# x blocks 2 and 3 in the memory of the first query quarter, bounds and own norms by products, output weights in halves, and the second chunk's block work kept together

## What was changed

The x blocks had two buffers (`x2`); now blocks 2 and 3 lie in `wq_a_mem`, the memory of the first query quarter, and their loads wait for nothing. That quarter is loaded only after the fourth block's products. Loads are in another order, and `w_out` comes in two halves. The bounds `lb` are worked out on 4 columns per partition and spread by one product with a matrix of ones, where they were worked out on 512 columns. The own tokens' norms are doubled over the partitions by a product with `pair`, where four small DMAs did it. `acc` moves to a row of `levels`. The z product of block 1 has a bank of its own. The lists of all engines are in another order: in the second chunk longer runs of block work between longer runs of slots, and the peer queries 5, 6 and 7 come earlier.

```diff
-XBUF = [0, 1, 1, 0, 1, 0, 1, 0]
+        x_first = wq_a_mem[:].rearrange("p (n c t) -> p n c t", c=DC, t=P)
+        xb = [x2[:, 0], x2[:, 1], x_first[:, 0], x_first[:, 1], x2[:, 1], x2[:, 0], x2[:, 1], x2[:, 0]]
-        B_Z, B_I, B_SUF, B_KDV, B_Q, B_S = 0, 1, 2, 3, 6, 7
+        B_I, B_SUF, B_KDV, B_Q, B_S = 1, 2, 3, 6, 7
+        B_Z, B_LB = [0, 6] + [0] * (BLOCKS - 2), 4
...
 SyncE, loads in order
             x_block(0)
-            load(g1c[:], a["g1"], L["g1_in"])
-            projection_in(0, "z")
-            squares_input(0)
-            x_block(1)
-            projection_in(1, "i")
+            gains_in(g1c[:], "g1", "g1_in")
+            projection_in(0, "z", 0)
+            x_block(1)
+            projection_in(0, "z", 1)
+            projection_in(0, "z", 2)
+            squares_input(1)
+            projection_in(1, "i", 1)
+            projection_in(0, "z", 3)
+            projection_in(1, "i", 0)
+            projection_in(1, "i", 2)
+            squares_input(0)
...
             load(w_swkv, a["w_swkv"], L["swkv_in"])
-            own_roots(0)
-            load(sink[:], a["c_sink"], L["sink_in"])
-            for k in range(4, BLOCKS):
-                squares_input(k)
-            sp.wait_ge(S["i"], 2)
             x_block(2)
+            x_block(3)
+            squares_input(7)
+            queries_in(2, 0, 1)
+            alibi_in(0)
+            keys_in(0, 12, "sk_in")
+            own_x(0)
+            squares_input(4)
+            x_block(4)
+            squares_input(6)
+            x_block(5)
+            output_weights_in(1)
+            squares_input(5)
+            output_weights_in(0)
             queries_in(0)
+            queries_in(2, 1, DC)
             queries_in(1, 0, 6)
             queries_in(1, 6, DC)
-            queries_in(2, 1, DC)
             queries_in(3)
...
 TensorE, new
+            def bounds_spread():
+                pe.wait_ge(S["lbd"], 2)
+                mm(bank(B_LB), ones[:], lb_diag, start=True, stop=True).then_inc(S["lbp"], 1)
+            def own_roots(g):
+                mm(bank(B_QT[0])[:, OWN_COL:OWN_COL + 1], pair[OWN], stat[OWN, 2, 4 * g:4 * g + 1], start=True, stop=True).then_inc(S["own"], 1)
 TensorE, order at the start
-            forgets(0, 0, 8)
+            forgets(0, 0, 6)
+            forgets(1, 0, 4)
             values(0, 0, 4)
-            forgets(1, 0, 8)
-            values(0, 4, 8)
+            forgets(0, 6, 8)
+            values(0, 4, 6)
+            forgets(1, 4, 6)
+            values(0, 6, 8)
+            bounds_spread()
+            forgets(1, 6, 8)
             values(1, 0, 8)
...
 TensorE, before the first gather
-            mixed_out(0, 1, mix_sw, 0, 4)
+            own_state()
+            mixed_out(0, 1, mix_sw, 2, 4)
+            queries_and_gate(1, 4, 6)
             outputs_turned(0)
-            queries_and_gate(1, 4, 5)
+            queries_and_gate(1, 6, 7)
             mixed_out(0, 0, mix_hg, 0, 4)
-            queries_and_gate(1, 5, 6)
+            queries_and_gate(1, 7, 8)
             turned_x(0)
-            own_state()
             peer_queries(0, 0, 4)
-            queries_and_gate(1, 6, 7)
+            halves_summed(0, B_Y[0])
             peer_turned(0)
-            halves_summed(0, B_Y[0])
-            queries_and_gate(1, 7, 8)
+            normed_rows(0, 1, 2)
             peer_scores(0)
+            window_projected(1, 0, 16)
+            normed_rows(0, 0, 1)
             peer_queries(1, 0, 4)
-            window_projected(1, 0, 16)
...
 VectorE, the head's end and the second chunk
-            silu(1)
             choose(0, 15)
             slots(0, 4)
...
-            chosen(3, 12, 15)
-            slot(42)
-            weights(1, 3)
-            slots(43, 45)
-            choose(3, 15)
-            slots(45, 47)
+            choose(3, 13)
+            slots(44, 46)
+            choose(3, 15)
+            decayed_keys(7)
             grown_state(1)
+            choose(3, 14)
+            slots(46, 48)
```

More of the change, by code:

```diff
@@ L440, in constants @@
                 v.memset(undo[:], float(np.log(LN_SCALE)))
[L441 to L456, removed]
+                v.memset(ones[:], 1.0)
             def keys_and_forget(n, step):
                 keys = kk_of(n)
-                if step == 1:
+                if step == 0:
+                    dve.wait_ge(S["ex"], n + 1)
+                    if n > 0 and is_own(n - 1):
+                        dve.wait_ge(S["logf"], n)
+                        dve.wait_ge(S["KT"], n // 4 + 1)
+                    s.step(v.scalar_tensor_tensor(ff[:], ez[:], 1.0, rz[:], ALU.add, ALU.mult))
+                elif step == 1:
                     if n == 5:
@@ L832, in _ @@
             decayed(0, 3)
+            inverse_norms(3)
             decayed_keys(3)
@@ L908, in _ @@
             keys_and_forget(6, 3)
+            chosen(3, 3, 5)
+            cap(7)
             keys_and_forget(6, 4)
-            slot(29)
-            choose(2, 15)
-            slot(30)
-            chosen(3, 0, 2)
-            slot(31)
-            cap(7)
+            total_after(5)
+            slot(32)
             total_carried(6)
-            slot(32)
+            total_after(6)
+            slots(33, 35)
             decayed(1, 2)
-            slot(33)
-            chosen(3, 2, 5)
-            slot(34)
-            total_after(6)
             keys_and_forget(7, 0)
@@ L943, in _ @@
-            chosen(3, 12, 15)
-            slot(42)
-            weights(1, 3)
-            slots(43, 45)
-            choose(3, 15)
-            slots(45, 47)
+            decayed(1, 3)
+            slots(37, 39)
+            chosen(3, 7, 12)
+            weights(1, 3)
+            slots(39, 41)
+            total_after(7)
+            slots(41, 43)
+            choose(3, 12)
+            slot(43)
+            choose(3, 13)
+            slots(44, 46)
+            choose(3, 15)
+            decayed_keys(7)
@@ L949, in _ @@
             grown_state(1)
-            slots(47, 49)
+            choose(3, 14)
+            slots(46, 48)
             outputs(1)
-            slot(49)
+            slots(48, 50)
             mixed(1)
+            first_x(1)
             slot(50)
-            first_x(1)
-            slot(51)
             turned_x(1)
+            slots(51, 56)
             inverse_norm(1, B_Y[1])
-            slots(52, 56)
-            chosen(4, 0, 4)
+            choose(4, 0)
             slot(56)
-            chosen(4, 4, 8)
@@ L1015, in _ @@
-            slot(101)
-            chosen(7, 8, 10)
-            slot(102)
-            chosen(7, 10, 12)
-            slot(103)
-            chosen(7, 12, 14)
-            slot(104)
-            choose(7, 14)
-            slots(105, 107)
+            chosen(5, 9, 13)
+            slots(67, 71)
+            choose(5, 13)
+            chosen(6, 0, 2)
+            choose(5, 15)
+            choose(6, 2)
+            choose(5, 14)
+            slots(71, 73)
+            chosen(6, 3, 8)
+            slot(73)
@@ L1024, in _ @@
+            chosen(6, 8, 10)
+            slots(74, 88)
+            chosen(6, 10, 14)
+            choose(6, 15)
+            slots(88, 92)
+            choose(7, 0)
+            choose(6, 14)
+            chosen(7, 1, 3)
+            first_chunk_finish()
+            slots(92, 98)
+            chosen(7, 3, 10)
+            slots(98, 104)
+            choose(7, 10)
+            slots(104, 107)
+            chosen(7, 11, 15)
+            slots(107, 114)
             choose(7, 15)
-            slots(107, 128)
+            slots(114, 128)
@@ L1269, in _ @@
             x_root(0)
-            part_scaled(1)
             peer_scores(0)
             peer_queries(1)
-            exps_silu(1)
+            normed_rows(0)
             peer_turned(1)
             gate_exps(0)
-            normed_rows(0)
+            slots(0, 4)
+            peer_queries(2)
             peer_scores(1)
-            slot(0)
-            peer_queries(2)
+            peer_turned(2)
             window_scaled(1)
-            slot(1)
-            peer_turned(2)
-            slots(2, 4)
@@ L1284, in _ @@
-            peer_scores(2)
-            slot(4)
-            queries_turned(1)
-            window_turned(1)
-            slots(5, 8)
+            slots(4, 7)
             exps_and_logs()
             exps(4)
-            slots(8, 11)
+            window_turned(1)
+            slots(7, 9)
+            queries_turned(1)
+            slots(9, 11)
             exps_and_logs()
+            gate_exps(1)
+            peer_queries(3)
+            peer_scores(2)
+            keys_turned(1)
             window_exps(1)
@@ L1294, in _ @@
             log_forget(4)
+            slots(11, 13)
+            exps_and_logs()
             exps(5)
-            gate_exps(1)
-            slot(11)
-            peer_queries(3)
-            slot(12)
-            keys_turned(1)
-            slot(13)
-            peer_turned(3)
-            slot(14)
-            probs_turned(1)
-            slot(15)
-            exps_and_logs()
```

(208 more changed lines are left out.)

643 lines of the change are left out of this document (312 added, 331 removed).

## What the kernel has to compute

```python
def reference(x, norm1_g, w_in, hg_lb_logits, hg_norm_g, sw_sinks, w_out, norm2_g,
              peer_wq, peer_subkeys, peer_u, peer_v, final_norm_g):
    lb_all = jnp.cumsum(jax.nn.softmax(hg_lb_logits, axis=0), axis=0)
    h = _rmsnorm(x, norm1_g[0])
    proj = h @ w_in[0]                       # q, z (forget), i (value), gate, window q, window k and v
    hg_out = _hgrn2_group(q, z, i, gate, lb_all[0], hg_norm_g[0])   # state over all earlier tokens
    sw_out = _swa_group(q_w, k_w, v_w, sw_sinks[0])                 # own chunk and the one before
    x = x + concatenate([hg_out, sw_out]) @ w_out[0]
    x = x + _peer(_rmsnorm(x, norm2_g[0]), peer_wq[0], peer_subkeys[0], peer_u[0], peer_v[0])
    return _rmsnorm(x, final_norm_g)

def _peer(h, wq, subkeys, u, v):
    q = h @ wq                               # 8 heads, two halves of 128
    s1, s2 = q[..., :128] @ subkeys[0], q[..., 128:] @ subkeys[1]
    ...                                      # 16 best of each, 16 best of the 256 sums
    idx = e1 * PEER_NKEYS + e2
    gates = softmax(sc)
    act = gelu(einsum('td,thkd->thk', h, u[idx]))
    return einsum('thk,thkd->td', act * gates, v[idx])
```

## Where the time went without the edit

| | before |
|---|---|
| median of 3 runs | 578.2 us (577.48 to 579.87) |
| the profiled execution's own time | 580.09 us |
| its span, slowest core (all cores 572.2 to 578.3) | 578.3 us |
| PE, DVE, ACT, POOL busy | 77%, 60%, 39%, 27% |
| bytes moved by DMA, mean rate | 175.20 MB, 303 GB/s |
| of these the gathers' queue | 134.23 MB, 69.2% of 16 engines' span |
| mean granted TensorE clock, slowest core | 0.836 |

### One profiled run, no edit

One profiled execution on the slowest core, in us unless ns is written; L12 is line 12 of the kernel. 1 busy time (PEld: TensorE's weight loads), 2 busy tenths in 40 slices (PEclk: granted clock), 3 DMA queues, 4 the chain that ended last, 5 costly groups with the idle time before them and its releaser, 6 DMA issues.

```text
span 578.3 us, 5630 instructions; the slowest of 8 cores (572.2 to 578.3 us)
## 1 busy us (share of the span) xinstructions
PE 447.3 (77%) x1802; PEld 167.2 (29%) x1802; DVE 346.1 (60%) x832; ACT 225.6 (39%) x591; POOL 155.5 (27%) x139
## 2 busy tenths in 40 slices
PE   5799999999997999888776695754755765666574
PEld 2334544556532333322232241310210120110111
DVE  0264268637498678868683678387457537544333
ACT  0233723213537564364564343424232432422223
POOL 0100111011332433332242263533153233332410
PEclk9988989998998999998799896876595595555768
DMA  8999982239999899999999999999999999999993
GB/s 235 331 319 317 320 288 78 84 122 299 315 339 322 267 305 340 340 330 313 339 342 341 340 308 335 340 341 342 334 330 335 342 334 330 343 339 333 343 337 124
DMA packets 26956, 175.20 MB, mean 303 GB/s; under 512 B 3952, under 2 KB 3952, under 8 KB 9392
## 3 DMA queue, kind: packets, MB, share of 16 engines
q0 software_dynamic: 18720, 134.23, 69.2%
q1 hardware_dynamic: 8128, 40.49, 21.4%
q10 hardware_dynamic: 80, 0.13, 0.1%
HBM read 174.31 MB, written 0.52 MB: 302 GB/s over the span
## 4 chain that ended last, share of the span: by engine, by line
DMA 43%; PE 23%; DVE 15%; SPq 7%; ACT 6%; issue 3%; POOL 2%; POOLq 0%; DVEq 0%; ACTq 0%
DMA pool<-peer_uv,rows 30%; SPq L261 7%; DMA wout<-peer_uv,rows 6%; PE ps L1715 6%; DVE pool L769 4%; DMA xblk<-xT 4%; DMA pool<-peer_uv,apart 4%; PE ps L1418 3%; PE ps L1431 3%; PE ps L1672 2%; PE ps L1635 2%; PE ps L1504 1%; ACT L1205 1%; ACT diag L1202 1%; ACT wts L1199 1%
## 5 line engine op out<-in xcount | busy, mean ns | idle before, releaser
L1715 PE MATMUL ps<-pool,diag 128*64 128x512 f32 x384 | 124.2, 730 | 73.3 <-ACT diag L1202 72.7
L378 POOL DMA_INDIRECT pool<-peer_uv,rows x93 | 103.9, 1117 | 210.0 <-PE ps L1715 186.7
L1196 ACT ACTIVATE dots<-dots 128x1 f32<-128x1 f32 x128 | 25.9, 202 | 196.5 <-DVE pool L769 141.8
L769 DVE SCALAR_TENSOR_TENSOR pool<-pool,h 128x1024 f32<-128x1024 f32 x60 | 73.2, 1223 | 42.3 <-DMA pool<-peer_uv,rows 39.7
L1715 PE MATMUL ps<-wout,diag 128*64 128x512 f32 x128 | 55.0, 958 | 38.5 <-ACT diag L1202 38.5
L769 DVE SCALAR_TENSOR_TENSOR pool<-pool,xblk 128x1024 f32<-128x1024 f32 x36 | 44.1, 1225 | 49.0 <-DMA pool<-peer_uv,rows 47.4
L1418 PE MATMUL ps<-wzi,xblk 128*128 128x512 f32 x128 | 65.0, 644 | 7.1 <-DMA wzi<-w_z 7.0
L1715 PEld LDWEIGHTS ps<-pool,diag 128*64 128x64 f32 x384 | 22.3, 153 | 156.5 <-ACT diag L1202 134.8
L1431 PE MATMUL ps<-wzi,xblk 128*128 128x512 f32 x128 | 62.7, 622 | 4.0 <-DMA wzi<-w_i 3.3
L769 DVE SCALAR_TENSOR_TENSOR wout<-wout,xblk 128x1024 f32<-128x1024 f32 x28 | 34.3, 1225 | 38.6 <-DMA wout<-peer_uv,rows 38.6
L378 POOL DMA_INDIRECT wout<-peer_uv,rows x32 | 34.7, 1086 | 55.5 <-PE ps L1715 50.1
(11 more groups left out here) (272 smaller groups left out, 547.8 us busy)
## 6 DMA issues: line engine op xcount, KB each, us to landing
xblk<-xT SPq DMA_DIRECT2D x8, 512.0 KB, 10.3
wout<-x SPq DMA_DIRECT2D x8, 512.0 KB, 29.4
wout<-w_out SPq DMA_DIRECT2D x1, 4096.0 KB, 16.4
wzi<-w_query SPq DMA_DIRECT2D x2, 2048.0 KB, 15.0
wzi<-w_z SPq DMA_DIRECT2D x4, 512.0 KB, 8.1
wzi<-w_i SPq DMA_DIRECT2D x4, 512.0 KB, 15.4
pool<-w_q SPq DMA_DIRECT2D x1, 2048.0 KB, 25.5
pool<-w_gate SPq DMA_DIRECT2D x1, 2048.0 KB, 29.1
```

What stands on the lines that cost most here:

```text
L378: pool.indirect_dma_start(rings[BUFFER[s]], None, a["peer_uv"], bass.IndirectOffsetOnAxis(ap=at, axis=0)).then_inc(uv_in[BUFFER[s]], 16)
L769: v.scalar_tensor_tensor(u[BUFFER[n]], u[BUFFER[n]], 1.0, h2[g], ALU.mult, ALU.mult, accum_out=dots[:, n:n + 1]).then_inc(S["dot"], 1)
L1196: s.step(f(dots[:, n:n + 1], dots[:, n:n + 1], ACT.Gelu))
L1715: done = mm(bank(B_ACC[g])[half * T:(half + 1) * T], diag[:, n % DIAGS], vr[BUFFER[n]][:, half * HW:(half + 1) * HW], start=(m == 0), stop ...
```

## A guess before measuring

TensorE was taken to bound the kernel up to the first gather, DMA behind it. Terms of 3 + 3 + 1.5 - 1.5 = 6 us gave 572 us, 8 times in 10 between 563 and 580.

## Measured

The kernel now needs 2.1% more time.

The changed kernel takes 590.42 us (median of 4 runs, 590.25 to 590.67) against 578.04 us before: in the mean of the runs 1.0209 times as long, with a 95% interval of 1.0186 to 1.0232, or 12.1 us more. The prediction was 572 us, so it went the wrong way.

The account below looks back on a forecast made before the run.

Parts of the forecast that it names:

- TensorE sets the first gather and DMA what follows: Up to the first gather, at 136.1 us, TensorE sets the pace; behind it DMA does, at 341 GB/s.
- The wait of 22.81 us for x block 2 counts for little: In the chain: the wait looks large, but TensorE had other work meanwhile, so little was counted for it.
- 3 us less idle time at the start: Up to 30 us: x block 1 early lets each z piece serve two blocks, so TensorE idles 3 us less.
- 3 us for filling the ring and the hole between 168 and 200 us: Window product and silu moved fill the gathers' ring earlier; with the hole at DMA share 0.91, 3 us gained.
- The sum: The gains and loss added over the whole kernel: 3 + 3 + 1.5 - 1.5 = 6 us, so 572 us.
- 1 to 2 us from the small bounds and the own norms without DMA: The smaller bounds and the own norms without DMA give 1 to 2 us at most, summed as 1.5 us.
- 1 to 2 us lost by the late row numbers of slot 48: Rows of slots 48 on come only behind slot 45 and the state's growth: a DMA hole of 1 to 2 us.
- The strongest way to the other side, at 582 us: Long block work, like z before slot 30, runs the ring of 5 dry several times, 3 us each: 582 us.

## Afterwards

### Why the prediction went the wrong way

The main cause, about half of the 2.09%, is one step of VectorE, the scaling of x block 6. The change moved it from behind slot 20 to ahead of slot 18. Its input can be loaded only once the fifth block's value product has left the memory, at 205 us, and takes 9.8 us to land between the gathers. So VectorE stood 2.3 to 5.0 us there, TensorE stood up to 6.8 us for slot 18 and went on at a granted clock of 0.53, no buffer came free, GpSimd stood 11.3 us between two gathers on the slowest core, and DMA fell to 163 GB/s between 228 and 236 us. With that step alone put back the changed kernel was 0.97% instead of 2.09% slower (6.5 us of 12.1); with that step alone moved early in the kernel before, ahead of slot 17, that kernel lost 1.84%.

The second cause is in the head, the part up to the first gather: GpSimd scaled x blocks 2 and 3 while VectorE worked on the silu of the first chunk, which a product of TensorE waits for. VectorE's operations took up to 2.27 us instead of 0.69, TensorE paused, its clock fell behind the pause, and the first gather came 4.8 us later. With the change kept up to the first gather and the old order of VectorE, ScalarE and TensorE behind it, the kernel was 0.69% slower, 3.7 us in the mean span. With GpSimd held back in that kernel until silu was done it was still 3.2 us more, since GpSimd then met VectorE's next operations. Held back one step longer, until the carried total of block 1, the mean span was 572.1 us against 571.8 us before. With both mended the changed kernel's mean span was 580.6 us and that of the kernel before 580.9 us on the same chip, equal to some 1.5 us.

Point by point:

- **TensorE sets the first gather and DMA what follows: right.** Between 90 and 105 us TensorE is busy all the time after the change too, and from 335 to 560 us DMA's mean share is 0.99 in both kernels. A hole in the gather stream was hardly made good where the step alone was moved early in the kernel before: a lag of 10.7 us at slot 18 and 9.6 us at slot 126. In the changed kernel the mean lag fell from 11.3 us at slot 36 to 7.6 us at slot 126.
- **The wait of 22.81 us for x block 2 counts for little: right.** It is gone from the chain after the change, and the first gather came no earlier, not even with the collision taken away.
- **3 us less idle time at the start: wrong.** The prediction gave the first loads credit because the early x block 1 lets each piece of z serve two blocks. TensorE's idle time up to 30 us stayed as it was, 10.1 us against 10.3 us on the slowest cores, and 9.9 us in the mean of the cores of either kernel: the chain there now waits 18.04 us for the last piece of the value weights, behind two x blocks and the tables.
- **3 us for filling the ring and the hole between 168 and 200 us: wrong in sign.** This is the step that failed most. The hole between 168 and 200 us stayed (mean share of the cores 0.92, before 0.91), and behind it a larger one opened: from 200 to 240 us the slowest core's rate was 276 GB/s, where it was 329 GB/s. The sum had no term for a step that waits for a load; this one cost 6.5 us. I read the new lists by the length of the runs between slots and by the row numbers, and did not put each step that waits for a load beside the time at which the load can start. The trace of before had that time, 206.98 us.
- **1 to 2 us from the small bounds and the own norms without DMA: not seen.** The sum had no term either for what the early x blocks 2 and 3 would start: they met VectorE at work. Before, x block 2 was scaled at 66.5 us, behind silu's end at 62.5 us. With the collision taken away the first gather was at 135.0 us, where it was at 134.5 us before, so the new head as a whole brings nothing that was measured; these two parts were not tested alone.
- **1 to 2 us lost by the late row numbers of slot 48: neither shown nor ruled out.** The mean lag went from 8.2 us at slot 40 to 9.1 us at slot 48 and 9.4 us at slot 56, but with the new head and the old order behind it, where those row numbers come early, it went from 1.9 to 2.4 and 3.6 us as well.
- **The strongest way to the other side, at 582 us: right direction, wrong mechanism, and too small a loss.** It blamed the long runs of block work on TensorE, with the z product ahead of slot 30 as the case. With that run spread, on the kernel with the scaling of x block 6 put back, the time was 1.0085 times that of before, against 1.0097 without, each to 0.3%. In the main it was not the length of a run but a step in it that waits for a late load.

The Trainium skill (SBUF — State Buffer, section Who interferes with whom) says that a VectorE instruction with two inputs in SBUF contends with a GpSimd instruction that reads SBUF. The trace agrees: 0.69 us alone, 1.78 to 2.27 us beside GpSimd's product. The Trainium skill (TensorE: Matmul & The Clock Gate, Part 1) also says that the array's clock is gated by how busy it has been; the trace agrees here too, with 0.65 and 0.78 in the 12 us behind a pause and 1.00 without one.

What stays open: 1.4 us of lower DMA rate between 272 and 296 us; how much is real of the 0.28% between the whole, 2.09%, and the sum of the two causes, 1.12% and 0.69%, since the intervals are as wide as that; and why the changed kernel with the scaling of x block 6 put back and GpSimd held back for silu alone took 587.89 us, 1.7% more than the kernel before, at a mean clock of 0.81 to 0.82.

### What to carry to other kernels

In a list that an engine works through in order, place a step that waits for a load by the earliest time at which the load can be issued plus its landing time under the traffic of that stretch, not by when its result is wanted. With a ring of five buffers VectorE's waits of 5 us and of 10.6 us both became holes in the gather stream, and the larger one came out as 9.6 us at the last slots. Before a load is brought forward, ask what its landing starts: here it started work on GpSimd that met VectorE on the chain that TensorE waited for. Moving the one suspected step to about the same place in the old kernel is a cheap test of such a theory: here it shows the mechanism clearly, but the size only roughly, since the wait came out twice as long.

### What the runs showed of the hardware

- A plain load of 512 KB took 9.8 us to land while gathers held the DMA engines at 300 GB/s and more.
- A VectorE operation on 512 columns with two tensors in SBUF took 0.69 us alone and 1.78 to 2.27 us when it began while a GpSimd product of 1024 columns ran. That product took 1.90 us in the kernel before, 1.89 us when it had begun before VectorE's operation, and 2.35 us when it began 0.1 us after one.
- In the 5 us with a pause of 2.6 us TensorE's granted clock was 1.00; over the next 6 us it was 0.65 and over the 6 us after that 0.78, with TensorE busy for 5.2 and 6.0 us. Without the pause it stayed at 1.00 at the same place.
- After VectorE's wait at x block 6, TensorE stood 6.8 us and had a granted clock of 0.53 over the 8 us from 220 us on.
